# Input projection weights of a hybrid encoder block: 16 KB row pitch in HBM instead of 10 KB halves side by side

## The chip, the cores and the metric

The kernel runs on the 8 cores of one Trainium2 chip, the same program on each core, with no exchange between the cores. The metric is the device time in microseconds of the slowest core. A lower number is better. Before the change the median of three runs is 257.27 us (257.17 to 257.29).

## The reference

One block of an encoder on 256 tokens of width 1024, in float32. What matters here is the first half:

```python
mod = (cond @ w_ada[i] + b_ada[i])[:, None, :]
shift1, scale1, gate1, shift2, scale2, gate2 = jnp.split(mod, 6, axis=-1)

h = _normalize(x) * (1.0 + scale1) + shift1
proj = h @ w_in[i] + b_in[i]
f_in = proj[..., :FOURIER_WIDTH]
q, k, v = jnp.split(proj[..., FOURIER_WIDTH:], 3, axis=-1)
...
mix = jnp.concatenate([mix_a, mix_b], axis=-1) @ w_out[i] + b_out[i]
x = _layer_norm(DEEPNORM_ALPHA * x + (1.0 + gate1) * mix, ln1_gain[i], ln1_bias[i])

h = _normalize(x) * (1.0 + scale2) + shift2
ffn = _peer(h, w_peer_q[i], peer_subkeys[i], peer_u[i], peer_v[i])
x = _layer_norm(DEEPNORM_ALPHA * x + (1.0 + gate2) * ffn, ln2_gain[i], ln2_bias[i])
```

`w_in` has 1024 rows (the width of `h`) and 2560 columns: 256 for the Fourier heads and three times 768 for queries, keys and values. `_peer` picks 128 experts for each token (16 for each of 8 heads) and gathers one row of `peer_u` and one of `peer_v` for each of them.

## The kernel before

Each core owns 32 of the 256 tokens. It computes keys, values and the Fourier input for all 256 tokens, and everything else for its own 32. All weights come from HBM once, into eight slots in SBUF (`piece`, lines 75 to 78), which are used again as soon as their contents have been consumed.

**The input projection.** The 1024 rows of `w_in` are cut into eight blocks of 128 rows; two blocks make a quarter `q` (0 to 3). In SBUF a quarter is one odd slot (1, 3, 5, 7) of 5120 words a partition: row p of the quarter's first block in words 0 to 2559, row p of its second block in words 2560 to 5119. On the host (line 1071) the weights are put in the same form: `win[q, p, :]` is one row of 20 KB, and each of its halves, 10 KB, is loaded by a DMA of its own (lines 281 and 282), so that work on the first half can begin before the second is there. `WEND` is 2560, the words of a half.

For each quarter ScalarE rounds a half to the upper part `win_hi` (line 394), VectorE and GpSimd compute the lower part `win_lo` (lines 527 and 345), and TensorE multiplies three products of upper and lower parts (line 814) into PSUM. Ahead of it VectorE weighs the quarter's columns of `w_ada`, which came into an even slot (`acc`, lines 519 and 521).

**The order of the loads.** Nearly all loads are issued by SyncE (SP), on one queue, in the order of the loop on line 264: after `x` and some small tables, the pieces 0 to 7, that is `ada1` quarter 0, `win` quarter 0 (two DMAs), `ada1` quarter 1, and so on; then the pieces 8 to 15 from `wmid` (output projection, gate, scale and shift: 2 MB each, 16 KB a partition), which wait until the input projection has done with their slots (`pe_win`); then `PEERQ` and `PEERQ + 1` (query weights of the experts), which wait for `pe_gate`, the second of them in two halves of 8 KB a partition (lines 284 and 285); then `skT` (line 291) and `GATE2`. A DMA to 128 partitions is one packet for each partition. The packets of a later DMA of this queue lie behind those of an earlier one.

**The experts.** The last stage is 32 gathers (line 357), issued by GpSimd: each takes 128 rows of 8 KB out of `peer_uv` into one of nine expert slots, waits for a free slot (`pe_y`), and is used by VectorE (line 718), ScalarE (line 471), VectorE (line 721) and TensorE (line 999). Which rows are gathered follows from `skT` and the queries (lines 968 to 985 and 651 to 683).

```python
                if n in ADA:
                    sp.dma_start(slot[:, :], ada1[n // 2]).then_inc(in_piece[n], 16)
                elif n in WIN:
                    sp.dma_start(slot[:, 0:WEND], win[n // 2, :, 0:WEND]).then_inc(in_half[n // 2], 16)
                    sp.dma_start(slot[:, WEND:], win[n // 2, :, WEND:]).then_inc(in_piece[n], 16)
```

Of the kernel before, what the change touches and what calls it, by code (L numbers as in the profile page):

```python
# [30 lines left out]

WK, WV, WQ, WF, WEND = 0, AW, 2 * AW, 3 * AW, 3 * AW + FW

T_IDENT, T_MASK, T_SEQ, T_SUM, T_SAME, T_FREQ, T_IOTA, T_GROUP, T_END = (
# [18 lines left out]
def peer_encoder(nc, x, xq, pos, small, rows, open_rows, in_bias, table, chan, ada1, win, wmid, w_fourier, skt,  # L55
# [4 lines left out]
    with ExitStack() as ctx:  # L60
# [10 lines left out]
        def sem(name):  # L71
            return ctx.enter_context(nc.semaphore(name))
# [146 lines left out]
        in_piece = [sem(f"in_piece{n}") for n in range(20)]  # L219
        in_half = [sem(f"in_half{n}") for n in range(5)]  # L220
# [35 lines left out]
        @block.sync  # L256
        def _(sp):
            for t in range(2):
                sp.dma_start(hn3[:, t, :], x[t]).then_inc(in_x[t], 16)
            sp.dma_start(smalls[:, :], small).then_inc(in_small, 16)  # L260
            sp.dma_start(poss[:, :], pos).then_inc(in_small, 16)
            sp.dma_start(const[:, :], table).then_inc(in_table, 16)

            for n in (*range(16), PEERQ, PEERQ + 1, GATE2, GATE2 + 1):
                slot = piece[n % 8]
                if n == 7:

                    sp.wait_ge(pe_wcs, 1)
                if n in (8, 10, 12, 14):

                    sp.wait_ge(pe_win, (n - 8) // 2 + 1)
                if n == PEERQ:

                    sp.wait_ge(pe_gate, 1)
                if n == GATE2:

                    sp.wait_ge(pe_z, 1)
                if n in ADA:
                    sp.dma_start(slot[:, :], ada1[n // 2]).then_inc(in_piece[n], 16)
                elif n in WIN:  # L280
                    sp.dma_start(slot[:, 0:WEND], win[n // 2, :, 0:WEND]).then_inc(in_half[n // 2], 16)
                    sp.dma_start(slot[:, WEND:], win[n // 2, :, WEND:]).then_inc(in_piece[n], 16)
                elif n == PEERQ + 1:
                    sp.dma_start(slot[:, 0:2048], wmid[n - 8, :, 0:2048]).then_inc(in_half[4], 16)
                    sp.dma_start(slot[:, 2048:4096], wmid[n - 8, :, 2048:4096]).then_inc(in_piece[n], 16)
                else:
                    sp.dma_start(slot[:, 0:4096], wmid[n - 8]).then_inc(in_piece[n], 16)
                if n == PEERQ + 1:

                    sp.wait_ge(pe_kT, 4)  # L290
                    sp.dma_start(skT[:, :], skt).then_inc(in_sk, 16)
            sp.wait_ge(final_ok, 1)
            sp.dma_start(out, hq[:, :]).then_inc(stored, 16)
            sp.wait_ge(stored, 16)
# [805 lines left out]
```

## Time and profile before

| What | Value |
|---|---|
| median of three runs | 257.27 us (257.17 to 257.29) |
| the profiled execution, its own time | 257.7 us |
| span of its slowest core (core 6), first to last instruction | 255.9 us |
| spans of the eight cores | 253.2 to 255.9 us |
| moved by DMA on core 6 | 80.27 MB, 314 GB/s over the span |
| TensorE busy | 60% of the span |
| VectorE busy | 56% |
| ScalarE busy | 20% |
| GpSimd busy | 26% |

The profiled execution took 1.8 us more than the span of its slowest core; that is what lies around the first and the last instruction. It is 0.4 us longer than the median of the three runs. The profile cuts the span into 40 slices of 6.4 us. Its DMA digits say how much of each slice the core's 16 DMA engines were moving packets, and the line under it how many GB/s that made. The chain of work that ended last is followed back from the last instruction, at each step to what released it.

### The profile page before, as it was taken

How to read it: one execution, taken by the hardware profiler on the slowest of the kernel's cores; microseconds unless marked ns; L12 is line 12 of the kernel's file. 1: busy time of each engine (PE TensorE's matmuls, PEld its weight loads, DVE VectorE, ACT ScalarE, POOL GpSimd, SP SyncE). 2: the span in 40 equal slices, each digit the busy share in tenths (PEclk: the TensorE clock that was granted, in tenths of full speed). 3: DMA queues.
4: the chain of work that ended last, by engine and by line, in shares of the span. 5: the costliest groups of instructions: out<-in, count | busy, mean ns of one | idle time of the engine just before them, and what ended most of it. 6: DMA issues, size and time to landing. Idle time of an engine off the chain costs nothing.

```text
span 255.9 us, 2996 instructions; the slowest of 8 cores (253.2 to 255.9 us)
## 1 busy us (share of the span) xinstructions
PE 153.7 (60%) x1146; PEld 88.9 (35%) x1146; DVE 143.1 (56%) x330; ACT 50.0 (20%) x103; POOL 67.8 (26%) x79
## 2 busy tenths in 40 slices
PE   6397999679975897899864552633333333433241
PEld 3156976457754674576432120000000000000000
DVE  1169549693897347614216998644545454444454
ACT  2223350602406014330123003000000000000020
POOL 4088730613307000000000750432323222200000
PEclk9999999959999597999999775555555555555555
DMA  6999999999999999999999799999999999999920
GB/s 170 292 302 364 323 340 341 333 327 328 345 358 335 350 341 341 325 346 329 343 340 327 260 292 295 353 338 339 328 346 346 338 323 356 343 330 344 301 95 20
DMA packets 9664, 80.27 MB, mean 314 GB/s; under 512 B 1385, under 2 KB 1833, under 8 KB 2354
## 3 DMA queue, kind: packets, MB, share of 16 engines
q1 hardware_dynamic: 4608, 46.16, 53.6%
q0 software_dynamic: 4736, 33.62, 39.2%
q10 hardware_dynamic: 306, 0.30, 0.4%
q8 instruction: 9, 0.15, 0.3%
q14 instruction: 5, 0.04, 0.1%
HBM read 79.95 MB, written 0.13 MB: 313 GB/s over the span
## 4 chain that ended last, share of the span: by engine, by line
DMA 44%; DVE 25%; PE 19%; issue 5%; ACT 3%; SPq 1%; POOL 0%; POOLq 0%; DVEq 0%; ACTq 0%
DMA experts<-peer_uv,ids 28%; DMA skT<-skt 9%; PE PS L814 8%; DVE acc L521 6%; DMA slot<-ada 6%; DVE experts L718 3%; PE PS L800 3%; DVE win_lo L527 2%; PE PS L870 2%; PE PS L792 2%; DVE hT_lo L565 2%; PE PS L999 2%; DVE wsel L721 1%; ACT hT_hi L409 1%; ACT ht L405 1%
## 5 line engine op out<-in xcount | busy, mean ns | idle before, releaser
L999 PE MATMUL PS<-experts,wsel 128*32 128x256 f32 x256 | 34.6, 634 | 63.9 <-DVE wsel L721 63.9
L357 POOL DMA_INDIRECT experts<-peer_uv,ids x32 | 30.5, 952 | 108.9 <-DVE ids L683 56.8
L718 DVE CUSTOM_DVE_ANT_0 experts<-experts,PS 128x1024 f32<-128x1024 f32 x32 | 39.1, 1221 | 35.1 <-DMA experts<-peer_uv,ids 35.1
L999 PEld LDWEIGHTS PS<-experts,wsel 128*32 128x32 f32 x256 | 6.5, 140 | 91.9 <-DVE wsel L721 91.9
L345 POOL TENSOR_TENSOR win_lo<-slot,win_hi 128x1024 fp32r<-128x1024 f32 x8 | 20.0, 2502 | 35.0 <-ACT win_hi L394 34.9
L814 PE MATMUL PS<-win_hi,hT_hi 128*128 128x512 f32 x48 | 23.0, 480 | 8.0 <-DVE win_lo L527 7.6
L870 PE MATMUL PS<-slot,csilr 128*32 128x256 f32 x256 | 19.9, 466 | 6.5 <-DMA slot<-wmid 6.5
L471 ACT ACTIVATE act_w<-dots 128x1 f32<-128x1 f32 x32 | 6.5, 203 | 85.2 <-DVE dots L718 85.2
L521 DVE SCALAR_TENSOR_TENSOR acc<-slot,csil,acc 128x512 f32<-128x512 f32 x28 | 21.1, 752 | 1.0
L814 PE MATMUL PS<-win_lo,hT_hi 128*128 128x512 f32 x48 | 21.4, 446 | 0.0
L814 PE MATMUL PS<-win_hi,hT_lo 128*128 128x512 f32 x48 | 21.2, 441 | 0.0
L394 ACT ACTIVATE win_hi<-slot 128x1536 fp32r<-128x1536 f32 x8 | 11.8, 1477 | 27.7 <-DVE acc L521 27.7
L814 PEld LDWEIGHTS PS<-win_hi,hT_hi 128*128 128x128 f32 x48 | 10.8, 224 | 12.9 <-issue 10.8
L721 DVE TENSOR_SCALAR wsel<-const,act_w,gate 128x32 f32<-128x32 f32 x32 | 9.7, 304 | 8.7 <-ACT act_w L471 8.7
L870 PEld LDWEIGHTS PS<-slot,csilr 128*32 128x32 f32 x256 | 9.2, 129 | 14.8 <-DMA slot<-wmid 7.7
L527 DVE TENSOR_TENSOR win_lo<-slot,win_hi 128x512 fp32r<-128x512 f32 x8 | 12.0, 1496 | 0.6 <-ACT win_hi L394 0.5
L814 PEld LDWEIGHTS PS<-win_hi,hT_lo 128*128 128x128 f32 x48 | 10.7, 222 | 2.7
L814 PEld LDWEIGHTS PS<-win_lo,hT_hi 128*128 128x128 f32 x48 | 10.8, 225 | 2.0
L565 DVE TENSOR_TENSOR hT_lo<-ht,hT_hi 128x512 fp32r<-128x512 f32 x4 | 6.9, 1728 | 3.5 <-ACT hT_hi L409 3.5
L800 PE MATMUL PS<-const,hn 128*128 128x64 f32 x32 | 7.1, 422 | 0.0
L800 PEld LDWEIGHTS PS<-const,hn 128*128 128x128 f32 x32 | 6.9, 333 | 0.0
L792 PE MATMUL PS<-ones,acc 128*128 128x1 f32 x32 | 4.9, 275 | 3.3 <-DVE acc L521 3.3
(184 smaller groups left out, 196.1 us busy)
## 6 DMA issues: line engine op xcount, KB each, us to landing
slot<-wmid SPq DMA_DIRECT2D x11, 2048.0 KB, 22.9
slot<-win SPq DMA_DIRECT2D x8, 1280.0 KB, 37.6
slot<-ada SPq DMA_DIRECT2D x4, 2048.0 KB, 32.3
slot<-wmid SPq DMA_DIRECT2D x2, 1024.0 KB, 21.2
hn<-x SPq DMA_DIRECT2D x2, 512.0 KB, 5.6
skT<-skt SPq DMA_DIRECT2D x1, 512.0 KB, 24.3
experts<-peer_uv,ids POOLq DMA_INDIRECT x32, 24.2
const<-table SPq DMA_DIRECT2D x1, 378.0 KB, 9.3
```

Of the source, the lines that this page charges most:

```text
L345: pool.tensor_tensor(lo3[q][:, kk, c], win3[q][:, kk, c], hi3[q][:, kk, c].bitcast(f32), ALU.subtract).then_inc(wlo_pool, 1)
L357: pool.indirect_dma_start(expert(n), None, peer_uv, bass.IndirectOffsetOnAxis(ap=ids[:, n:n + 1], axis=0))\
L394: act.activation(hi3[q][:, kk, :], win3[q][:, kk, 0:2 * AW], ACT.Copy).then_inc(whi_ok, 1)
L521: link(dve.scalar_tensor_tensor(acc[:, :], w[:, k, :], csil[:, k:k + 1], acc[:, :], ALU.mult, ALU.add), acc_ok if k == KD - 1 else None)
L527: dve.tensor_tensor(lo3[q][:, kk, c], win3[q][:, kk, c], hi3[q][:, kk, c].bitcast(f32), ALU.subtract).then_inc(wlo_dve, 1)
L565: dve.tensor_tensor(hT_lo3[:, k:k + 2, :], ht4[:, q % 2, :, :], hT_hi3[:, k:k + 2, :].bitcast(f32), ALU.subtract).then_inc(htl_ok, 1)
L718: dve.tensor_tensor_reduce(out=u, in0=u, in1=PS[:, 2048:3072], scale=1.0, scalar=0.0, op0=ALU.mult, op1=ALU.add, accum_out=dots[:, n:n + 1 ...
L721: dve.tensor_scalar(wsel3[:, n, :], own, act_w[:, n:n + 1], gate[:, n:n + 1], ALU.mult, ALU.mult)\
L800: last = mm(bank(2, 64 * k, 64 * k + 64), hn3[:, t, 128 * k:128 * k + 128], seq[:, t, :], start=t == 0, stop=t == 1)
L814: last = mm(bank(3 * t + n), h[:, k, tok], weights[:, kk, c], start=n == 2 and k == 0 and i == 0, stop=k == KD - 1 and i == 2, skip_group_ ...
L870: last = mm(quad(n, a, j), left(k), mid3(first + k // 4)[:, k % 4, QC * j:QC * j + QC], start=k == 0 and opening is None and not opened, s ...
L999: last = mm(quad(2, 0, j), wsel3[:, n, :], expert_v(n)[:, QC * j:QC * j + QC], start=n == 0, stop=n == GATHERS - 1)
```

## The change

On the host `win` becomes an array of eight blocks of 128 rows with 4096 words (16 KB) each, filled with zeros; the first 2560 words of a row (10 KB) are the weights, the other 6 KB are never read. The two DMAs of a quarter read from two blocks, each from the start of its rows. What arrives in SBUF, and where, is the same, and so are the number of DMAs, of packets and of bytes moved. The instructions of each engine and their order are the same.

```diff
 WK, WV, WQ, WF, WEND = 0, AW, 2 * AW, 3 * AW, 3 * AW + FW
+WPITCH = 4096
...
                 elif n in WIN:
-                    sp.dma_start(slot[:, 0:WEND], win[n // 2, :, 0:WEND]).then_inc(in_half[n // 2], 16)
-                    sp.dma_start(slot[:, WEND:], win[n // 2, :, WEND:]).then_inc(in_piece[n], 16)
+                    sp.dma_start(slot[:, 0:WEND], win[n - 1, :, 0:WEND]).then_inc(in_half[n // 2], 16)
+                    sp.dma_start(slot[:, WEND:], win[n, :, 0:WEND]).then_inc(in_piece[n], 16)
...
-    win = np.ascontiguousarray(w_in[0][:, order].reshape(4, 2, 128, WEND).transpose(0, 2, 1, 3)).reshape(4, 128, -1)
+
+    win = np.zeros((8, 128, WPITCH), np.float32)
+    win[:, :, 0:WEND] = w_in[0][:, order].reshape(8, 128, WEND)
```

Before, the rows that one DMA reads begin 20 KB apart, the first halves at 0, 20, 40 KB and so on from the start of the quarter, the second halves at 10, 30, 50 KB. After, they begin 16 KB apart in both. `win` takes 16.8 MB in HBM in place of 10.5 MB.

## Rows read from the trace of the kernel before

**Rows 1.** The page's head and its DMA slices, 6.4 us each, core 6.

```profile
span 255.9 us, 2996 instructions; the slowest of 8 cores (253.2 to 255.9 us)
...
DMA  6999999999999999999999799999999999999920
GB/s 170 292 302 364 323 340 341 333 327 328 345 358 335 350 341 341 325 346 329 343 340 327 260 292 295 353 338 339 328 346 346 338 323 356 343 330 344 301 95 20
```

**Rows 2.** The chain that ended last, in order of time: start us, us, what.

```profile
109.43 0.33 SPq L287
...
110.98 24.30 DMA skT<-skt
...
164.41 23.73 DMA experts<-peer_uv,ids
...
221.86 24.94 DMA experts<-peer_uv,ids
246.82 1.22 DVE experts L718
...
253.26 0.48 DVE hq L734
```

**Rows 3.** DMA issues: out<-in, engine, count, KB each, median us from issue to landing.

```profile
slot<-win SPq DMA_DIRECT2D x8, 1280.0 KB, 37.6
slot<-ada SPq DMA_DIRECT2D x4, 2048.0 KB, 32.3
slot<-wmid SPq DMA_DIRECT2D x2, 1024.0 KB, 21.2
skT<-skt SPq DMA_DIRECT2D x1, 512.0 KB, 24.3
```

**Rows 4.** Waits of engines and of SP's queue: us in total, times, longest us.

```profile
ACT win_hi L394 <- DVE acc L521: 27.7, 4, 10.8
...
SPq L287 <- PE PS L856: 68.3, 4, 23.1
```

**Rows 5.** DMA queue 1, 32 to 36 us, core 6: packets, MB, share of 16 engines.

```profile
q1 hardware_dynamic: 150, 1.38, 101.0%
```

**Rows 6.** Stretches on cores 3, 6, 7; the last two columns are DMA share and GB/s.

```profile
core 3: us, PE busy (x) PEld busy (x) DVE busy (x) ACT busy (x) POOL busy (x), PEclk, DMA share, GB/s
...
72.00:116.00 44.00, 35.93 (x306) 26.00 (x309) 23.46 (x53) 13.27 (x26) 5.22 (x2) 0.88 1.01 344
120.00:128.00 8.00, 6.65 (x108) 3.70 (x98) 3.14 (x11) 1.09 (x3) 0.00 (x0) 1.00 0.99 324
...
core 6: us, PE busy (x) PEld busy (x) DVE busy (x) ACT busy (x) POOL busy (x), PEclk, DMA share, GB/s
32.00:36.00 4.00, 4.00 (x22) 3.10 (x22) 0.90 (x4) 1.81 (x2) 0.00 (x0) 1.00 1.01 345
20.00:68.00 48.00, 41.32 (x201) 33.65 (x202) 33.51 (x51) 15.77 (x18) 20.48 (x20) 0.93 1.00 338
72.00:116.00 44.00, 35.96 (x306) 26.03 (x306) 23.74 (x53) 13.24 (x26) 5.23 (x2) 0.88 1.00 341
120.00:128.00 8.00, 6.97 (x112) 3.93 (x104) 3.10 (x12) 1.19 (x3) 0.00 (x0) 1.00 0.99 346
...
core 7: us, PE busy (x) PEld busy (x) DVE busy (x) ACT busy (x) POOL busy (x), PEclk, DMA share, GB/s
32.00:36.00 4.00, 4.00 (x17) 2.82 (x18) 2.15 (x5) 3.30 (x4) 1.28 (x1) 1.00 1.04 319
...
72.00:116.00 44.00, 37.20 (x341) 26.33 (x340) 22.84 (x54) 13.24 (x26) 5.24 (x2) 0.88 1.00 337
```

## The prediction

> **What bounds the kernel now.** The change touches nothing but addresses in HBM, so the first thing to read is whether anybody waits for the DMA engines. The DMA slices of the page answer that [rows 1]: from the second slice to the 38th the digit is 9, with one 7 in the 23rd, so the 16 engines move packets nearly all the time from 6 to 243 us, at some 340 GB/s. Next the chain that ended last [rows 2]. From 110.98 us on it is mostly transfers: 24.30 us until `skT` lands, then waits of some 24 us for gathers of experts, the last landing at 246.82 us; behind it are 7 us of arithmetic.
>
> The wait for `skT` is a wait for bytes, not for its issue. Four transfers are issued within 1.6 us from 109.43 us on: 2.1 MB of `PEERQ`, its two halves of 1024 KB and 512 KB of `skT` [rows 2, 3], together 4.7 MB. At 341 GB/s (the rate of 72 to 116 us on this core [rows 6]) that is 13.8 us, yet the last of them needs 24.3. So 10.5 us of earlier transfers still lay ahead of them. SP does wait for the input projection before it issues `wmid`, 68.3 us in four waits [rows 4], but the queue is filled early enough to cover these waits. Therefore a microsecond taken off the engines' work between 15 and 70 us comes out at `skT`, in the choice of experts behind it, in the gathers and at the end. One added comes out there too.
>
> The computation of the projection does not wait for `win`: ScalarE, which touches a half first, waits 27.7 us for VectorE's `acc` [rows 4], and no wait for `win` is among the larger ones. A half that lands earlier is used no earlier. The only way from this change to the end goes through the engines' time.
>
> **The change part by part.** Removed and added instructions: none; 1024 packets of 10 KB before and after, the same order on the queue. Cost 0, and no cover is needed. The destination is the same. The 6 KB of zeros in each row are not read. What is left is the rate at which the 8 transfers of 1280 KB, 10.49 MB [rows 3], pass through engines that are full.
>
> Price of `win` now: in 32 to 36 us the queue moves 1.38 MB in 150 packets [rows 5]; 16 of them are tiny completions, and the other 134 have 10.3 KB on average, so nearly all of this is `win`. The eight cores show 319 to 345 GB/s in this stretch, with cores 7 and 6 as the ends [rows 6]; their mean is 332. So `win` costs 10.49 MB / 332 = 31.6 us of the engines.
>
> Price after: the trace has no row of 10 KB at a pitch of 16 KB. Its neighbours:
>
> - Whole rows of 16 KB at that pitch, `wmid` from 72 to 116 us: 337 (core 7) to 344 (core 3), mean of the eight 341 GB/s [rows 6]. `win` at 341 takes 30.8 us, a gain of 0.8.
> - Parts of rows at that pitch, the two halves of 8 KB of `PEERQ + 1`, which fill most of 120 to 128 us: 324 (core 3) to 346 (core 6), mean of the eight 335.5 GB/s [rows 6]. At the mean `win` takes 31.3 us, a gain of 0.3; at the lowest 32.4, a loss of 0.8; at the highest 30.3, a gain of 1.3.
>
> A cross-check over the whole mixed stage, `win` and `ada` together, 18.9 MB [rows 3]: core 6 moves 338 GB/s in 20 to 68 us and 341 in 72 to 116 [rows 6]. If the mixed stage went at 341, it would be 18.9 x (1/338 - 1/341) = 0.5 us shorter. So the whole shortfall of this stage is half a microsecond, less than the 0.8 from the short stretch.
>
> I take the half rows, 335.5, since they are the nearest: the same pitch, the same start, and only a part of each 16 KB read. **The sum is -0.3 us**: 257.7 - 0.3 = 257.4 on the profiled execution. That one stands 0.4 above the median of the runs shown, so on the median 257.27 - 0.3 is about **256.9 us**. The ends are -1.3 and +0.8.
>
> A change of 0.2% is 0.5 us, about what a measurement of this kernel can tell from none. The sum lies inside it.
>
> Against the change speaks a rule of the Trainium skill, DMA: Bandwidth & Descriptors, section Latency and other measured facts: rows of HBM at a pitch of a large power of two are read more slowly, 207 GB/s at 512 KiB against 214 with a padded pitch and only 103 at 4 MiB, and a few KiB of padding restore the rate. By the smallest pitch that it lists, 3% on `win`, an estimate from that page would be a loss of 1.0 us. Its pitches are far larger than 16 KB, and no run here shows them.
>
> **The rivals.**
>
> *Faster: where a row starts is what slows `win`.* It is the only large transfer whose rows cross the multiples of 16 KB in the tensor, and in its own stretch it is the slowest, 332 against 341. If the starts are the cause, it goes at 341 or at the best half row's 346: 0.8 to 1.3 us less, 256.0 to 256.5. For it: the two rates. Against it: the scatter of a short stretch (319 to 345) holds 341 well, the mixed stage lacks only 0.5 us, and the odd length of 10 KB, which stays, would serve as a cause as well.
>
> *Slower: 10 of each 16 KB.* Before, the starts of the rows walk through 0, 4, 8 and 12 KB of a 16 KB window, and all addresses of it are read equally often. After, the same 10 KB of every window are read and the other 6 never. If the memory spreads its load by those address bits, some of its parts get 1.6 times the load while others idle, in all 8 transfers and on all cores. It begins to show once `win` falls under 327 GB/s (32.1 us, +0.5); at the lowest half row, 324, it gives +0.8, 258.1 us, and more if the spread is worse. For it: core 3's 324. Against it: core 6 reads half rows at 346, and whatever spreads whole rows at this pitch does not stall them. The page's rule on pitches would work in this direction; the 341 of `wmid` at a pitch of 16 KB disagrees with it at that size, for whole rows.
>
> *The change moves something else.* `win` is 6.3 MB longer, so the tensors behind it, the experts among them, may lie elsewhere in HBM. A percent on the 83 us from 164 to 247 us [rows 2] would be 0.8 us, in either direction. Nor does any view show where a tensor itself begins: "multiples of 16 KB" holds from its start. If that start is odd, the rows are still 16 KB apart, and the forecast above, which rests on the pitch, stands.
>
> **How the numbers follow.** Forecast, the row's start matters little and the gain is 0 to 0.5: 0.45. Starts matter: 0.33. Uneven load: 0.16. Something else moved: 0.06, half to each side. So faster by over 0.2%: 0.36; within 0.2%: 0.45; slower: 0.19. Cases of both signs stand beside the likeliest, whose own range is 256.8 to 257.5. The range over all runs from the best half row to the lowest, 257.27 - 1.3 to 257.27 + 0.8, **256.0 to 258.1**: it leaves out the far part of "faster" (0.05), about half of "slower" (0.08) and most of the last case (0.05).
>
> **What would show it right or wrong.** Right: the mean of the eight cores in 32 to 36 us stays between 327 and 341 GB/s; 20 to 68 us stays at 337 to 342; `skT` lands at 135 us, within half a microsecond. The packet count and the bytes of queue 1 stay as they are. "Starts matter" shows as 341 or more in 32 to 36 us, with `wmid`'s stage beginning about 1 us sooner and everything behind it by the same amount. "Uneven load" shows as less than 327 there, while 72 to 116 us keeps 341. Wrong in its reasoning would be: a stage rate that moves while the end stays (then the queue did run dry somewhere), a time that moves while the rates between 15 and 70 us stay (then another tensor or the experts' stage has changed), or a `win` much faster than 346 GB/s, which no large row of this trace reaches on average.

## The result, and the profile after

The change makes the kernel slower by half a percent: 258.25 us (median of 8 runs, 257.76 to 258.98) against 257.18 us of before beside it (8 runs), a ratio of 1.0048 with a 95% interval of 1.0031 to 1.0064, or 1.2 us. The forecast was 256.9 us and the top of its range 258.1.

The page of the changed kernel, its head, its DMA slices and the first queue:

```profile
span 256.2 us, 2996 instructions; the slowest of 8 cores (253.1 to 256.2 us)
...
DMA  6999999999999999999999799999999999999920
GB/s 169 273 343 301 351 315 340 333 345 304 363 347 333 349 351 325 340 345 327 343 345 343 253 279 313 335 338 335 345 351 327 344 352 339 338 342 349 316 73 20
...
q1 hardware_dynamic: 4608, 46.16, 53.6%
```

The engines are as full as in [rows 1], and queue 1 moves 46.16 MB in 4608 packets, as it did before. So the work is the same, and only its pace can have changed. From the fourth slice to the tenth the rates swing between 301 and 351 here; in [rows 1] the fifth to the tenth lie between 323 and 341. (The two pages show different cores, 2 here and 6 there.)

The same stretches as in [rows 6], for cores 6 and 7:

```profile
core 6: us, PE busy (x) PEld busy (x) DVE busy (x) ACT busy (x) POOL busy (x), PEclk, DMA share, GB/s
32.00:36.00 4.00, 4.00 (x19) 2.92 (x19) 1.58 (x5) 2.73 (x3) 0.70 (x1) 0.50 1.00 342
20.00:68.00 48.00, 40.56 (x205) 32.86 (x206) 31.82 (x50) 15.66 (x18) 22.23 (x19) 0.79 0.99 333
72.00:116.00 44.00, 35.92 (x316) 25.96 (x318) 22.83 (x52) 13.24 (x26) 5.22 (x2) 0.88 0.99 342
...
core 7: us, PE busy (x) PEld busy (x) DVE busy (x) ACT busy (x) POOL busy (x), PEclk, DMA share, GB/s
32.00:36.00 4.00, 4.00 (x19) 2.92 (x19) 1.61 (x5) 2.76 (x3) 0.73 (x1) 1.00 0.99 335
20.00:68.00 48.00, 42.35 (x205) 34.45 (x206) 31.72 (x50) 15.14 (x17) 22.12 (x19) 0.93 0.99 333
72.00:116.00 44.00, 35.92 (x313) 25.97 (x315) 22.89 (x52) 13.24 (x26) 5.21 (x2) 0.88 1.00 346
```

The mixed stage, 20 to 68 us, fell on all eight cores: 328 to 333 GB/s, mean 331, where before had 337 to 342, mean 338.5. The stage of `wmid` did not: mean 343 against 341. The loss of rate sits where the change is.

The chain that ended last, in order of time, of the slowest core (core 2):

```profile
106.28 0.33 SPq L288
106.65 0.49 SPq L285
107.18 26.49 DMA slot<-wmid
133.72 1.30 PE PS L969 x16
...
136.44 0.70 PE PS L983 x16
...
165.62 22.15 DMA experts<-peer_uv,ids
```

The DMA issues of the same core:

```profile
slot<-wmid SPq DMA_DIRECT2D x11, 2048.0 KB, 26.4
slot<-win SPq DMA_DIRECT2D x8, 1280.0 KB, 39.1
...
slot<-wmid SPq DMA_DIRECT2D x2, 1024.0 KB, 25.6
...
skT<-skt SPq DMA_DIRECT2D x1, 512.0 KB, 27.6
```

Core 2 cannot be set against core 6 of [rows 2, 3] directly: its `skT` was issued some 3 us earlier, and so waited longer. On the means of the eight cores, `win` lands 38.2 us after its issue in place of 36.8 (the median of its eight transfers on each core), and `skT`, issued 0.3 us earlier than before, lands at 134.3 us in place of 133.4. On this core the chain does not pass through `skT`: it waits for the transfer issued just ahead of it, the second half of `PEERQ + 1` (26.49 us, landing at 133.67). So it is on seven of the eight cores in both profiles; on the mean of the cores this half lands at 132.6 us and before at 131.8. The first matmul that reads `skT` (line 983, 982 before) comes behind both transfers and serves as the mark in what follows: on the mean of the eight cores it begins at 135.6 us, and before at 134.4. That is 1.1 us, about the loss of the medians. From there it passes through the choice of experts to the end, though not on each core alike: these two profiled executions, taken singly, differ by only 0.3 us (257.7 and 257.96), and over 12 runs of the changed kernel beside 35 of before (r_after below) the mean core is 0.8 us longer and the slowest 1.2.

How a queue that moved nearly the same bytes can land 1.1 us later shows in two further numbers. From 0 to 120 us the mean core moved 326.2 GB/s after and 327.1 before: 0.11 MB less, worth 0.3 us at 341 GB/s. (The mixed stage alone overstates the loss, since the stretch of 8 to 20 us became quicker, 339 GB/s against 320.) The rest is balance: a transfer has landed when its last packet has, and the 16 engines do not keep step. (A packet's record does not name its engine; that the first packet of a transfer belongs to the quickest engine and the last to the slowest is inferred.) In the single packets of the trace, on the mean of the cores, the first packet of `wmid` begins at 64.2 us before and 64.3 after, so the quickest engine is about as far as it was; the last packet of `win` ends at 69.2 us before and at 70.5 after. The last packet of `skT` ends at 133.0 before and 133.9 after, while the median packet of `skT` is at 128.6 in both.

### The profile page after: what moved, and what is told of

Read it like the earlier page. It is cut to its first block, busy times and chain, and to the rows that moved or that the text cites. A ratio compares the mean times of both kernels' runs of the same rounds, so it can differ in the third digit from the quotient of the medians.

```text
span 256.2 us, 2996 instructions; the slowest of 8 cores (253.1 to 256.2 us)
## 1 busy us (share of the span) xinstructions
PE 158.5 (62%) x1146; PEld 91.1 (36%) x1146; DVE 142.3 (56%) x330; ACT 50.1 (20%) x103; POOL 68.3 (27%) x79
## 3 DMA queue, kind: packets, MB, share of 16 engines
q1 hardware_dynamic: 4608, 46.16, 53.6%
## 4 chain that ended last, share of the span: by engine, by line
DMA 44%; DVE 25%; PE 19%; issue 5%; ACT 4%; SPq 1%; POOL 0%; POOLq 0%; DVEq 0%; ACTq 0%
DMA experts<-peer_uv,ids 28%; DMA slot<-wmid 10%; PE PS L815 7%; DVE acc L522 6%; DMA slot<-ada 6%; DVE experts L719 3%; PE PS L801 3%; PE PS L793 2%; PE PS L871 2%; PE PS L1000 2%; DVE win_lo L528 1%; DVE ht L563 1%; ACT win_hi L395 1%; DVE hT_lo L566 1%; DVE wsel L722 1%
## 5 line engine op out<-in xcount | busy, mean ns | idle before, releaser
L815 PEld LDWEIGHTS PS<-win_hi,hT_hi 128*128 128x128 f32 x48 | 10.9, 226 | 10.7 <-issue 8.7
L528 DVE TENSOR_TENSOR win_lo<-slot,win_hi 128x512 fp32r<-128x512 f32 x8 | 9.9, 1238 | 0.6 <-ACT win_hi L395 0.5
L755 PE MATMUL PS<-bias_row,ones 1*128 1x512 f32 (+1 forms) x8 | 5.5, 859 | 2.3 <-DMA bias_row<-in_bias 2.3
```

What stands on the lines that cost most here:

```text
L528: dve.tensor_tensor(lo3[q][:, kk, c], win3[q][:, kk, c], hi3[q][:, kk, c].bitcast(f32), ALU.subtract).then_inc(wlo_dve, 1)
L815: last = mm(bank(3 * t + n), h[:, k, tok], weights[:, kk, c], start=n == 2 and k == 0 and i == 0, stop=k == KD - 1 and i == 2, skip_group_ ...
```

## The experiments

Theories before the first group of runs: **A**, uneven load (10 of each 16 KB are read); **B**, gaps between rows and halves that no longer lie side by side cost; **C**, the longer `win` moves the other tensors. **D** (balance between the engines) and **E** (a block of 128 rows is slow by its own address) were formed from the first and the second group. The four groups ran on different chips (before took 257 to 261 us on them), so stage rates are compared within a group only. The table is in the order of the groups, parted by empty rows. "Rate" is GB/s from 20 to 68 us and "first use" the time at which the first matmul that reads `skT` begins, both means of the eight cores of one profiled execution, whose own time can lie off the median of its runs: by 2 us for e6_pitch32 (263.26 against 261.3), by 0.9 for g1_before_20m, by less for the others.

| Run | Ratio to before (95%) | Rate | First use, us |
|---|---|---|---|
| e4_moved | 0.9945 (0.9922 to 0.9968) | 337.1 | 135.2 |
| e3_dense | 0.9969 (0.9942 to 0.9996) | 338.4 | 135.6 |
| e1_pitch20 | 0.9992 (0.9970 to 1.0014) | 328.9 | 137.0 |
| e6_pitch32 | 1.0020 (0.9995 to 1.0045) | 337.0 | 138.2 |
| | | | |
| e8_same_size | 0.9999 (0.9975 to 1.0024) | 337.6 | 133.9 |
| r_before | 0.9994 (0.9977 to 1.0012) | 339.9 | 134.5 |
| e9_after_moved | 1.0003 (0.9984 to 1.0022) | 336.2 | 134.7 |
| r_after | 1.0047 (1.0028 to 1.0065) | 331.2 | 135.8 |
| | | | |
| g1_before_20m | 0.9993 (0.9972 to 1.0015) | 336.6 | 136.0 |
| f6_offset6 | 1.0055 (1.0033 to 1.0078) | 333.0 | 136.3 |
| f7_blocks | 1.0135 (1.0102 to 1.0168) | 327.8 | 137.6 |
| e7_second_at_end | 1.0160 (1.0129 to 1.0192) | 302.6 | 139.7 |
| | | | |
| h3_moved_again | 0.9970 (0.9950 to 0.9990) | 336.5 | 135.2 |
| h4_pitch24 | 1.0033 (1.0015 to 1.0050) | 332.9 | 137.3 |
| h1_mirror | 1.0170 (1.0148 to 1.0192) | 305.0 | 142.0 |
| h2_even_blocks | 1.0329 (1.0302 to 1.0356) | 308.2 | 145.9 |

Within each group the times stand in the order of the first use of `skT`, but for runs that differ by less than their intervals. The rate of the stage does not order them so well: e6_pitch32 keeps its rate and is late (in an execution that was the slowest of its twelve), h2_even_blocks has a better rate than h1_mirror and is far later.

One more order shows in the table. In each group, the runs in which unread bytes lie beside every row (e1, e6; e9, r_after; f6, f7, e7; h4, h1, h2) stand below those in which the rows lie side by side (e3, e4; e8, r_before; g1; h3), in part by less than the intervals.

**First group: other pitches, other places.** e1, e3 and e6 change one number:

```diff
-WPITCH = 4096
+WPITCH = 5120
```

(e3_dense: 2560; e6_pitch32: 8192.) e4_moved leaves the rows of before and adds three empty quarters behind them:

```diff
+    win = np.concatenate([win, np.zeros((3, 128, 2 * WEND), np.float32)], 0)
```

> The halves stay apart in eight blocks as in the change, with unread words behind each row, but the rows begin 20 KB apart, so that their starts walk through 0, 4, 8 and 12 KB of a 16 KB window. Uneven load (theory A): the mixed stage of 20 to 68 us is back at 338 GB/s on the mean of the cores (331 with the change) and the time within 0.4 us of before. Lost neighbourhood (theory B: unread gaps and halves that no longer lie side by side cost): 331 GB/s or less and about 1.2 us over before. Moved tensors (theory C): the stage stays at 331 or 338 by chance, and the time differs from before by what the experts' stage does.

> Each half row block is dense: 128 rows of 10 KB with nothing between them, eight blocks. The starts walk through 0, 10, 4, 14, 8, 2, 12 and 6 KB. Theory A: all addresses read equally, so 338 GB/s or a little more in 20 to 68 us and the time of before within 0.4 us. Theory B: denser than before, so more than 338 GB/s and up to 1 us less than before. Theory C: as before, since the tensor has its old size.

> The layout of before, with 7.9 MB of zeros behind the weights that are never read, so that only the place of the other tensors in HBM may change. Theories A and B: 338 GB/s in 20 to 68 us, the time of before within 0.4 us. Theory C: about 1 us more than before, with the loss outside the stage of the input projection.

> The change with rows that begin 32 KB apart in place of 16. Theory A with a window of 16 KB: as with the change, 331 GB/s in 20 to 68 us and 1.2 us over before; with a window of 32 KB or more only 10 of 32 are read, and it is clearly worse, 320 GB/s or less and 3 us or more over before. Theory B: as with the change, since the gaps are there either way. Theory C: differs from the change outside the stage only.

e3 has 338 GB/s, as A says, and is faster than before by 0.3% (0.8 us), which is the gain that B had for it; A had the time of before within 0.4 us. e1 has the time of before, as A says, but the lower rate that B says; its first use is 1.3 to 1.7 us behind e3 and e4. So this group does not decide between A and B. e6 has the rate of before and not the 320 or 331 of A, and its time cannot be told from that of before; in its packets the last of `win` ends 10 us after the first of `wmid` begins, where e3 and e4 have 5. That is where theory D comes from. e4 was faster than before, which none of the three had said.

**Second group: layout or place.** r_before and r_after are the two kernels unchanged. e8_same_size has the rows of before in a tensor as large as the changed one, e9_after_moved the rows of the change in one as large as that of e4:

```diff
+    win = win[0:4 * 128 * 2 * WEND].rearrange("(q p c) -> q p c", q=4, p=128)
...
+    win = np.concatenate([win.reshape(-1), np.zeros(8 * 128 * 4096 - win.size, np.float32)])
```

> The kernel before, run as if it were a new one beside itself on the same chip: all theories expect a ratio of 1.000, and its profile gives the stage rates of before on this chip. The distance of the ratio from 1 shows what a comparison is worth.

> The changed kernel once more, on this chip. Theories A, B and C: slower than before by 0.3 to 0.6%. Theory D (the loss is not one of rate but of balance: with a pitch of a power of two each DMA engine reads its rows from the same few parts of the memory, some engines fall behind, and a transfer is done only when its slowest engine is): as well, with the last win packet ending 6 us or more after the first wmid packet has begun (5 us before).

> The rows of before (two halves side by side, 20 KB apart) in a tensor that is as large as the changed one (16.8 MB, the rest zeros that are never read), so that the other tensors lie where they lie with the change. Theories A, B and D: as before, 1.000 within 0.2%. Theory C: as the change, 0.3 to 0.6% slower than before.

> The rows of the change (16 KB apart) in a tensor of 18.4 MB, the size of the run e4_moved, so that the other tensors lie as in that run, which was 0.5% faster than before. Theory C: as fast as that run, 0.995 of before. Theories A, B and D: slower than before by 0.3 to 0.6%, as the change.

r_after repeats the loss (1.0047) and r_before shows no difference where there is none (0.9994). e8 is at 0.9999, so the place of the other tensors is not the cause: C is out for this change. e9, the rows of the change without a loss against before, fits no theory taken alone. But its tensor has the size of e4's, and there the rows of before were at 0.9945 and, repeated as h3, at 0.9970: against them e9 at 1.0003 loses 0.3 to 0.6%, as the change does (compared across chips). So a loss by the rows and a gain by the size together give this time. Its stretches of 20 to 68 us on cores 0 and 1 show something else:

```profile
core 0: us, PE busy (x) PEld busy (x) DVE busy (x) ACT busy (x) POOL busy (x), PEclk, DMA share, GB/s
20.00:68.00 48.00, 41.02 (x208) 33.22 (x209) 31.98 (x49) 15.63 (x18) 22.23 (x20) 0.79 0.99 328
core 1: us, PE busy (x) PEld busy (x) DVE busy (x) ACT busy (x) POOL busy (x), PEclk, DMA share, GB/s
20.00:68.00 48.00, 43.01 (x210) 35.20 (x209) 31.87 (x50) 16.90 (x20) 22.60 (x24) 0.89 1.00 341
```

Cores 0, 2, 4 and 7 move 328 to 333 GB/s, as with the change, and cores 1, 3, 5 and 6 move 341 to 343, no less than before. The rows are the same on all cores; that the tensor begins at another place in HBM for some of them is a guess, since no trace shows addresses. The packets split in the same way: the first four `win` transfers of core 0 have means of 453, 607, 421 and 595 ns, those of core 1 547, 458, 541 and 449. (A transfer is 128 packets of 10 KB, taken in the order in which they begin. This mixes neighbouring transfers, the later ones most: in the first quarter the last packet of `ada` ends 3 to 4 us after the first of `win` has begun; in the last quarter it is 5 us without the change and 7 with it, while a transfer of `win` takes some 4 us of the queue.) In r_after all eight cores have the quick-slow turns of core 0, 435, 583, 420 and 563 ns on the mean; r_before has 505, 483, 508 and 489.

**Third group: which bytes of the window, which block.** f6_offset6 puts every half row into the last 10 KB of its 16 KB, e7_second_at_end only the second halves (the line below is in both; f6 has the same in the line of the first halves, and the host fills the rows to match):

```diff
-                    sp.dma_start(slot[:, WEND:], win[n, :, 0:WEND]).then_inc(in_piece[n], 16)
+                    sp.dma_start(slot[:, WEND:], win[n, :, WPITCH - WEND:WPITCH]).then_inc(in_piece[n], 16)
```

f7_blocks takes first halves from blocks 0 to 3 and second halves from 4 to 7; g1_before_20m is e8 with a tensor of 21.0 MB. The second halves of f7, cut from its diff:

```diff
-                    sp.dma_start(slot[:, WEND:], win[n, :, 0:WEND]).then_inc(in_piece[n], 16)
+                    sp.dma_start(slot[:, WEND:], win[4 + n // 2, :, 0:WEND]).then_inc(in_piece[n], 16)
```

> The change with its eight blocks in another order in memory: the first halves of the four quarters in blocks 0 to 3, the second halves in blocks 4 to 7. With the change the packets of the eight transfers, in the order of the queue, were quick and slow by turns (means of 435, 583, 420, 563, 460, 537, 542 and 463 ns, where before had 483 to 508). Theory E (a block is slow by its own address): the same means by block, so in the order of the queue quick, quick, slow, slow, quick, slow, slow, quick; the time about as with the change, within 0.4% of it. If slow and quick go with the place in the queue (what flows beside a first or a second half), the second halves stay the slow ones. Theory A: no difference between the blocks matters, 331 GB/s in 20 to 68 us and 1.2 us over before.

> The change with each half row in the last 10 KB of its 16 KB, so that rows begin at 6 KB and end at a multiple of 16 KB. Theory A: as with the change, 10 of each 16 KB are read, 331 GB/s in 20 to 68 us and 1.2 us over before. If only the start at the multiple matters: as before, 338 GB/s and 1.000. Theory E: as with the change, quick and slow blocks in the same places.

> First halves in the first 10 KB of their 16 KB, second halves in the last 10 KB of theirs. Theory A: the window is read more evenly (4 KB of it twice, the rest once), so half of the loss or more is gone, 335 GB/s or better in 20 to 68 us and at most 0.6 us over before. Theory E: as with the change.

> The rows of before in a tensor of 21.0 MB, as large as that of e1_pitch20, which moved 328 GB/s in 20 to 68 us against 336 to 338 of its neighbours on that chip. Theory A and E (the rows' own addresses): as before, 336 to 339 GB/s and a ratio of 1.000. Theory C (place of tensors by size alone): 328 to 331 GB/s as in that run.

f6 loses 0.55%, as the change does: a start at a multiple of 16 KB is neither the good nor the harm. But its turns are reversed: the first halves are now the slow ones (603, 431, 585 and 456 ns). f7 loses 1.35% with nothing changed but the order of the blocks, which A has no place for; its means, 430, 528, 542, 599, 523, 519, 441 and 494 ns, are not those that E had by block either. e7, for which A had the smaller loss, has the larger: 302.6 GB/s and 1.6%. A and E are refuted as they were stated. B, which has no place for the block or the end of the window, cannot explain e7 and f7 either. g1 is at 0.9993, so the size of the tensor does not explain the 328.9 of e1.

The slices of e7's page show the slow stage in the sixth to the eleventh slice and the recovery in the twelfth:

```profile
GB/s 165 284 350 333 340 292 315 252 305 290 292 348 333 350 340 352 340 317 322 348 347 334 245 303 302 335 348 332 338 338 341 346 342 336 347 341 333 308 120 20
```

h1_mirror is e7 with the ends exchanged; h2_even_blocks leaves every second block empty; h4_pitch24 has `WPITCH = 6144`; h3 is e4 again. The first halves of h2 (the second ones read `win[2 * n, ...]`):

```diff
-                    sp.dma_start(slot[:, 0:WEND], win[n - 1, :, 0:WEND]).then_inc(in_half[n // 2], 16)
+                    sp.dma_start(slot[:, 0:WEND], win[2 * n - 2, :, 0:WEND]).then_inc(in_half[n // 2], 16)
```

> The mirror image of e7_second_at_end: first halves in the last 10 KB of their 16 KB, second halves in the first 10 KB of theirs. Theory A (10 of each 16 KB, with no part for the block): as e7 by the same evenness, so no prediction of its own but 335 GB/s. Theory D or E alone: as with the change, 330 GB/s and 0.5% slower.

> The change with every second block of 2 MiB left empty, so that all eight blocks of half rows begin 4 MiB apart; rows as with the change at the start of their 16 KB. Theory F: nothing turns the choice over between first and second halves, so nearly as in e7: 300 to 315 GB/s in 20 to 68 us and 1 to 2% slower than before. Theories A and D: as with the change, 330 GB/s and 0.5% slower.

> Eight blocks with rows 24 KB apart, so that they begin at 0 and 8 KB of a 16 KB window by turns, with 14 KB unread behind each. Theory F: every transfer puts as much on one part as on the other, so as before: 335 to 339 GB/s and within 0.3% of before. If gaps or a start at a multiple of 8 KB cost by themselves: 331 GB/s or less and 0.4% or more slower.

> e4_moved once more (rows of before, 7.9 MB of zeros behind them), on this chip. If the place of the other tensors is worth something: 0.995 of before again. If that run was an accident of its chip: 1.000 within 0.2%.

h1 came out as F had it: 305 GB/s and 1.7%. It is the mirror image of e7, so any account that treats both ends of the window alike would have had the same. h2 is the bolder case; it has the rate that F gave (308) but loses 3.3%, more than the 1 to 2%. The stretch of 20 to 68 us on core 0 of e7, h1 and h4, in this order:

```profile
20.00:68.00 48.00, 41.05 (x208) 33.13 (x207) 32.06 (x51) 16.91 (x20) 22.39 (x22) 0.79 0.99 303
20.00:68.00 48.00, 42.21 (x208) 34.32 (x209) 33.03 (x50) 15.40 (x17) 23.02 (x20) 0.96 0.97 304
20.00:68.00 48.00, 41.85 (x209) 33.89 (x208) 33.27 (x51) 16.17 (x19) 23.00 (x20) 0.96 1.00 333
```

The DMA slices of h2:

```profile
DMA  6999999999999999999995389999999999999930
GB/s 169 272 356 332 321 295 296 288 297 306 324 284 325 331 355 341 343 331 338 337 311 244 160 247 284 327 350 326 331 337 342 338 332 333 344 325 352 325 136 20
```

The stage is slow, as in e7, and behind it the engines stand still: 5 and 3 tenths busy in the 22nd and 23rd slice, where [rows 1] has 9 and 7. That fits a queue which most engines have emptied while the last one has not; the last `win` packet ends 15 us after the first `wmid` packet begins (6 in e7). That is D on top of F. h4 is at 333 GB/s and 1.0033, between what F gave it (335 to 339, within 0.3%) and what gaps by themselves would (331 or less, 0.4% or more).

So F foretold the rates of h1 and h2, and is not the whole of it. For the change itself it says least: its two halves should balance, and why the stage loses 7 GB/s all the same does not follow from F. h4, which by F leans on no part at all, has about the rate of the change (333, where its neighbour h3 has 336.5) and an interval (1.0015 to 1.0050) that overlaps with that of r_after. Together with the order by unread bytes noted under the table, this leaves B as a rival for the half percent of the change. That unread gaps cost something by themselves is neither shown nor excluded; what e7, f7, h1 and h2 show is that with the same gaps, or wider ones, the place of the bytes alone changes the loss from 0.5 to 3.3%.

## Why the prediction was wrong

**What bounds the kernel** held. The work is 4608 packets as before, nothing waits for `win` itself, and what the queue loses between 15 and 70 us comes out at the transfers behind it, at the experts and at the end. That it comes out at `skT` was read from core 6 alone; on the other seven cores of the kernel before, the chain passes through the second half of `PEERQ + 1`, one transfer earlier in the queue. In 16 runs the time followed the first use of `skT`; in the widest case, h2 against h3, 10.7 us there became 9.4 us at the end (0.0359 of 260.6 us).

**The step that failed is the price after.** I took the two halves of `PEERQ + 1` as the nearest row: 335.5 GB/s, a gain of 0.3 us, and 324 to 346 as bounds for a loss of 0.8 at most. The loss was 1.2 us; the mixed stage fell from 338.5 to 331 GB/s. The gain was not in the rows to begin with: it is the difference of 335.5 and 332 GB/s between two stretches of 8 and 4 us, and such stretches scatter by more. With nothing changed in them, 120 to 128 us shows 341 in the changed kernel, and 32 to 36 us shows 323 in r_before. Nor was the row a neighbour in kind. Those two halves are the first and the second 8 KB of the same 16 KB rows, issued one behind the other, and they flow together; what one leaves out, the other reads. The row was near in pitch and start, but not in which addresses are in flight at the same time, nor in leaving bytes of the tensor unread. (Which of the two makes it harmless was not tried.)

**The second failure is the currency.** The sum was made in the mean rate of the engines. Of the 1.1 us at the first use of `skT` the mean rate to 120 us accounts for 0.3; the rest is the growing distance of the last packets from the median ones, read as the slowest engine's. The bounds from rates could not hold that, whatever row they came from.

**The rival on the slower side** had the sign, and was given 0.16. As it stood, with all transfers leaning on the same 10 KB, it is refuted by e7: reading the window more evenly made it three times worse. A load spread unevenly by the address in another way, by which transfers beside each other lean on the same part, is what F says; it fits the rates of e7, f7, h1 and h2, and is not shown for the change itself.

**The rival that starts matter** is refuted by the result: the rows no longer cross a multiple of 16 KB, and the stage became slower. By f6 the start itself does not matter either: rows that begin at 6 KB lose as much as rows that begin at 0.

**The rule of the Trainium skill** on row pitches (DMA: Bandwidth & Descriptors, Latency and other measured facts) gave the right sign, and its estimate, a loss of 1.0 us, came nearer than my sum; the page's figures are for copies between HBM tensors at a pitch at least 32 times as large, so that is luck. As a mechanism it is not what the runs show: whole rows of 16 KB at a pitch of 16 KB move at 343 GB/s in the same profile, and f7 changes the loss from 0.5 to 1.35% at the same pitch.

**The sign to look for was badly chosen.** 32 to 36 us was to fall under 327 GB/s if the load was uneven. It shows 339 on the mean of the cores, since in the changed kernel it falls on the end of a quick transfer (the third); in r_before, without the change, it shows 323. Four microseconds cannot stand for a stage in which quick and slow transfers alternate; 20 to 68 us, also named, showed it.

**Left open.** What in the memory makes the change slower: which step failed is shown, and that the cause lies in the layout of `win` and not in the place of the other tensors; the cause behind it is not. Further, why the blocks 6 and 7 have their turns the other way round (542 and 463 ns; the mixing of neighbours by the order of beginning may do it), why e1_pitch20 has a low rate and no loss against before, and why 7.9 MB of zeros behind the rows of before gave 0.9945 and 0.9970 in two runs, while 6.3 and 10.5 MB gave 0.9999 and 0.9993. That layout, e4, and the dense blocks of e3 (0.9969) beat both kernels; their reasons were not found, and the addresses of the tensors are not visible in a trace.

## What to carry to other kernels

Where the DMA engines are the bound, the layout of a tensor in HBM has a price even if bytes, packets and order stay the same: here from a gain of 0.3% (dense blocks) to a loss of 3.3% for the same 10.5 MB. Do not argue from a row's start or pitch alone; at the same pitch the loss was 0.5 to 3.3%, depending on which bytes of the window and which blocks the transfers read. Where there is a choice, lay rows side by side: no layout with unread bytes beside every row beat before in these runs. Do not forecast a few tenths of a microsecond from stretches of 4 or 8 us; see first how far the same stretch scatters without a change. And read a queue by its last landings: the mean rate of a stage can be unchanged while they move.

## What the runs showed of the hardware

- The same 10 KB rows at the same pitch moved at 331 GB/s (first 10 KB of each 16), at 303 (first halves first 10 KB, second halves last 10 KB) and at 308 (every second block of 2 MiB), means of the eight cores in the same stage, on three chips; side by side, the rows moved at 338 to 340 on the first, 337 on each of the other two.
- With the same program, four cores moved this stage at 328 to 333 GB/s and four at 341 to 343 (e9_after_moved). Where the tensor lies for each core would explain it, but no trace shows that.
- The most frequent time of a 10 KB packet, and the median, is 385 ns in both kernels. In r_after 79% of the packets of the first transfer took at most 400 ns and 45% of those of the second; in r_before 58 and 71%.
- The 16 engines drift apart: the last packet of `win` ends 5 us after the first packet of `wmid` has begun in the kernel before, 6 to 7 us with the change, 8 at a pitch of 24 KB, 10 at a pitch of 32 KB and 15 with every second block empty.
